# Gate-decay projection as eight narrow fp32 products, with four pieces of work moved between stages

## The edit

The gate-decay unit is taken out of the mixer's list of units (31 become 30, and the places of all others move by one). Its weights are padded to 32 columns, loaded once, multiplied by the norm's gain on VectorE, and used in eight fp32 products of 32 columns on `x` itself, two for each of four column groups; the four partial sums are added by the second product, whose weights are repeated four times. Four pieces are moved: half of the first squares go ahead of the second unit's high part on ScalarE, and the first half of their accumulation ahead of its low part on VectorE; drive power 0 and the read powers move up one tile; the mixer's sum of squares moves to step 5 of the first S5 unit; and in the last feed-forward the low part for the second down unit moves behind the last hidden tile.

```diff
-M1 = {"alow": 0, "s5": 1, "k": 3, "q": 4, "v": 5, ...}
-DRIVE5 = (3, 5, 7, 9)
-PAIR_FIRST = 11
+M1 = {"s5": 0, "k": 2, "q": 3, "v": 4, ...}
+DRIVE5 = (2, 4, 6, 8)
+PAIR_FIRST = 10
...
+            def low_from_dram():
+                sp.wait_ge(read_ready, 1)
+                sp.dma_start(low_raw[:, :], A["win1_alow"]).then_inc(low_in, 16)
...
                         if nb + i == 0:
                             first_high()
+                            first_square(0)
                         else:
                             high(nb + i, 0, UNIT if i < tiles else tiles * P)
                         if nb + i == 1:
-                            first_square()
+                            first_square(KD // 2)
...
+                def a_low():
+                    pe.wait_ge(low_ready, 1)
+                    for r in range(2):
+                        for j in range(4):
+                            at = 4 * r + j
+                            last = pe.matmul(XB[3][F5 * j:F5 * (j + 1), :], low_w[:, at * F5:(at + 1) * F5],
+                                             x[:, at, :], start=r == 0, stop=r == 1)
+                    last.then_inc(alow_out, 1)
...
-                between[1] = {0: [sum_squares], 4: [spread_roots]}
-                between[2][1] = [a_up]
+                between[0][5] = [sum_squares]
+                between[1] = {0: [a_low, spread_roots], 4: [a_up]}
...
-                        unit(nb + i, 0, KD, 1 if i == 0 else 2, uhi, ulo, u_tile if i == 0 else None, between[i])
+                        unit(nb + i, 0, KD, 2, uhi, ulo, u_tile if i == 0 else None, between[i])
...
-                low(nb + 2, it, width)
+                if width:
+                    low(nb + 2, it, width)
...
-                    def up_turn(it, width=UNIT):
-                        for j in range(2):
-                            tile(nb + j, it, 2 * it + j + sum(HALVES[:h]), inv, width)
+                    def up_turn(it, widths_next=(UNIT, UNIT), late=False):
+                        for j, width in enumerate(widths_next):
+                            tile(nb + j, it, 2 * it + j + sum(HALVES[:h]), inv, 0 if late and j else width)
                             split_h(ht[:, (nb + j) % 2, :], 2 * it + j)
+                            if late and j:
+                                low(nb + j + 2, it, width)
...
-                    up_turn(tiles // 2 - 1, tiles * P)
+                    up_turn(tiles // 2 - 1, (tiles * P, tiles * P), tile is conv_tile)
...
+            def gained_low():
+                dve.wait_ge(low_in, 16)
+                gain = vec[:, VECS["mix_norm"]:VECS["mix_norm"] + KD].unsqueeze(2).broadcast_to([P, KD, F5])
+                dve.tensor_tensor(out=low_w[...], in0=low_raw[...], in1=gain, op=ALU.mult).then_inc(low_ready, 1)
...
-                jobs[1, 1] = lambda: drive_power(0)
+                jobs[1, 0] = lambda: drive_power(0)
                 for k in range(STEP5 + 1):
-                    jobs[1, 5 + k] = lambda k=k: read_power(k)
+                    jobs[1, 4 + k] = lambda k=k: read_power(k)
+                jobs[1, 17] = gained_low
...
-                freed(0, tt(out=alow[:, :], in0=bank_of(0, 0), in1=inv_first[:, :], op=ALU.mult))
+                tt(out=alow[:, :], in0=XB[3], in1=inv_first[:, :], op=ALU.mult).then_inc(alow_ready, 1)
...
-            low(1)
             for k in range(KD):
+                if k == KD // 2:
+                    low(1)
                 dve.wait_ge(first_sq, k + 1)
                 then(dve.tensor_tensor(out=acc[:, :], in0=acc[:, :], in1=first_squares[:, k, :], op=ALU.add))
```

More of the change, by code:

```diff
@@ L41 @@
 PAIRS = S // P
-M1 = {"alow": 0, "s5": 1, "k": 3, "q": 4, "v": 5, "r": 7, "gs": 9, "gg": 13, "pgla": 17, "glu": 21,
-      "ps5": 23, "wout": 27}
-M1_UNITS = 31
-DRIVE5 = (3, 5, 7, 9)
-PAIR_FIRST = 11
+M1 = {"s5": 0, "k": 2, "q": 3, "v": 4, "r": 6, "gs": 8, "gg": 12, "pgla": 16, "glu": 20,
+      "ps5": 22, "wout": 26}
+M1_UNITS = 30
+DRIVE5 = (2, 4, 6, 8)
+PAIR_FIRST = 10
 F5 = P // 4
@@ L237, in build @@
         z_hi = put("z_hi", [P, 4, S], F32R, at=at_kb(16))
+        low_raw = put("low_raw", [P, KD * F5], at=at_kb(100))
+        low_w = put("low_w", [P, KD * F5], at=at_kb(101))
         alow = put("alow", [P, S], at=at_kb(100))
@@ L348, in build @@
         aup_out = sem("aup_out")
+        low_in = sem("low_in")
+        low_ready = sem("low_ready")
+        alow_out = sem("alow_out")
+        alow_ready = sem("alow_ready")
         z_neg = sem("z_neg")
@@ L403, in build @@
         ffn_widths = sum(([UNIT] * t + [t * P] * KD for t in HALVES), [])
-        widths = ffn_widths + [D] + 16 * [UNIT] + 10 * [4 * 2 * P] + 4 * [UNIT] + ffn_widths \
+        widths = ffn_widths + 16 * [UNIT] + 10 * [4 * 2 * P] + 4 * [UNIT] + ffn_widths \
             + [A[M2_KIND[i][0] + "2"].shape[-1] for i in range(M2_UNITS)] + ffn_widths
@@ L471, in ffn1 @@
             def ffn1(up, down):
-                jobs = {(0, 1): late_loads, (0, 17): trig_to_dram, (0, 18): drive_from_dram, (1, 5): drive_to_dram,
-                        (1, 6): read_from_dram, (1, 15): read_to_dram, (1, 17): taps_to_dram}
+                jobs = {(0, 1): late_loads, (0, 17): trig_to_dram, (0, 18): drive_from_dram, (1, 4): drive_to_dram,
+                        (1, 5): read_from_dram, (1, 15): read_to_dram, (1, 16): low_from_dram, (1, 17): taps_to_dram}
                 nb = m0 = 0
@@ L489, in mixer1 @@
             def mixer1(nb):
-                src = [A["win1_alow"][0]] + [A["win1"][i] for i in range(16)] \
+                src = [A["win1"][i] for i in range(16)] \
                     + [A["pgla"][i] for i in range(4)] + [A["glu"][i] for i in range(2)] \
@@ L504, in mixer1 @@
                     load(nb + i, 0, src[i], src[i].shape[-1])
-                    if i == 3:
+                    if i == 2:
                         sp.wait_ge(pe_done, nb)
@@ L514, in mixer1 @@
                             sp.dma_start(x_kept[k], x[:, k, :]).then_inc(spilled, 16)
-                    if 4 <= i <= 6:
-                        table(i - 3)
+                    if 3 <= i <= 5:
+                        table(i - 2)
                     if i == M1["glu"]:
@@ L687, in mixer1 @@
             def mixer1(nb):
-                widths = [D] + 16 * [UNIT] + 10 * [4 * 2 * P] + 4 * [UNIT]
+                widths = 16 * [UNIT] + 10 * [4 * 2 * P] + 4 * [UNIT]
                 def bank_of(i, m):
@@ L757, in glu @@
                         a.then_inc(glu_act, 1)
-                jobs = {3: [log_gate], 5: [decays], 8: [decay_rest],
+                jobs = {2: [log_gate], 4: [decays], 7: [decay_rest],
                         M1["r"] + 2: [lambda: silu_r(0)], M1["r"] + 3: [lambda: silu_r(1)]}
@@ L869, in ffn1 @@
                         if nb + i == 1:
-                            first_square()
+                            first_square(KD // 2)
+                            act.wait_ge(vec_in, 16)
+                            act.wait_ge(const_made, 1)
                         if 2 <= i < tiles + 2:
@@ L892, in first_high, with first_square @@
                             .then_inc(piece_hi if q < 3 else w_hi, 1)
-            def first_square():
-                for k in range(KD):
+            def first_square(k0):
+                for k in range(k0, k0 + KD // 2):
                     act.activation(first_squares[:, k, :], x[:, k, :], ACT.Square).then_inc(first_sq, 1)
-                act.wait_ge(vec_in, 16)
-                act.wait_ge(const_made, 1)
             ffn1(ACT.Silu)
@@ L1003, in a_up @@
                     pe.wait_ge(aup_in, 16)
-                    pe.wait_ge(evac[nb % 2], nb // 2 + 1)
+                    pe.wait_ge(alow_ready, 1)
                     for m in range(2):
@@ L1477, in ffn @@
                     nb += KD
+            def gained_low():
+                dve.wait_ge(low_in, 16)
+                gain = vec[:, VECS["mix_norm"]:VECS["mix_norm"] + KD].unsqueeze(2).broadcast_to([P, KD, F5])
+                dve.tensor_tensor(out=low_w[:, :].rearrange("p (k f) -> p k f", k=KD),
+                                  in0=low_raw[:, :].rearrange("p (k f) -> p k f", k=KD), in1=gain,
+                                  op=ALU.mult).then_inc(low_ready, 1)
             def ffn1():
@@ L1996, in mixer1 @@
                 keep_inverse(inv_first)
-                done(0)
+                dve.wait_ge(alow_out, 1)
                 dve.wait_ge(read_out, 16 * 4)
                 dve.wait_ge(taps_out, 16)
-                freed(0, tt(out=alow[:, :], in0=bank_of(0, 0), in1=inv_first[:, :], op=ALU.mult))
+                tt(out=alow[:, :], in0=XB[3], in1=inv_first[:, :], op=ALU.mult).then_inc(alow_ready, 1)
                 dve.memset(state5[0][:, :, :, 0:1], 0.0)
@@ L2176, in lay_out @@
     a["win1"] = tiles(np.concatenate([s5, k, q, v_, r, gs, gg], 1), 2)
-    a["win1_alow"] = tiles(np.pad(low, ((0, 0), (0, P - 16))), 1)
-    a["aup"] = np.pad(g["gla_a_up_w"][0], ((0, P - 16), (0, 0)))
```

(3 more changed lines are left out.)

## What the kernel has to compute

```python
h = h + 0.5 * swiglu(rms_norm(h, ffn1_norm), ffn1_w1, ffn1_w3, ffn1_w2)        # first feed-forward
u = rms_norm(h, mix_norm)
s5_in, q, k, v, r, a_low, g_s5, g_gla = jnp.split(u @ w_in, split_idx, axis=-1)  # first mixer
y_s5 = s5_mixer(s5_in, ...)
# gla_mixer: a_low has 16 columns, w_a_up is 16 x 256
log_a = jax.nn.log_sigmoid(a_low @ w_a_up + b_a_up) / GLA_TAU
...
h = rms_norm_2(x, g_ffn)                                                         # last feed-forward
up = depthwise_conv(h @ w_up, conv_f_w, conv_f_b, FFN_CONV // 2)
act = jax.nn.gelu(up[..., :D_FF_2], approximate=True) * up[..., D_FF_2:]
x = x + act @ w_down
```

## Baseline

| | |
|---|---|
| Median of 3 runs | 1912.34 us (1910.85 to 1914.88) |
| Profiled execution: own time, span | 1913.9 us, 1912.2 us |
| TensorE matmul busy (PE) | 1868.7 us, 98% |
| TensorE weight loads (PEld) | 1491.8 us, 78% |
| VectorE (DVE), ScalarE (ACT) | 1237.5 us, 65%; 535.4 us, 28% |
| Chain that ended last, by engine | PE 68%, issue 20%, DVE 9%, ACT 1% |
| Mean granted TensorE clock | 0.991 of full speed |

### One profiled run, no edit

The page is one execution under the profiler, slowest core; times in us unless marked ns, Lnnn a source line. Parts: engine busy times, 40 slices in busy tenths (PEclk is TensorE's granted clock), DMA queues, the critical chain, the costliest instruction groups (busy, mean ns, idle before and its releaser), DMA issues.

```text
span 1912.2 us, 21585 instructions
## 1 busy us (share of the span) xinstructions
PE 1868.7 (98%) x8628; PEld 1491.8 (78%) x8628; DVE 1237.5 (65%) x1658; ACT 535.4 (28%) x492; POOL 46.4 (2%) x67
## 2 busy tenths in 40 slices
PE   8999999999999999999999999989999999999997
PEld 6888888778878778888888888866678888788875
DVE  6764567757745487443344779958875788736874
ACT  4333222132332222221221111248851122112210
POOL 0000000000000000000000000012200000000000
PEclk9999999999999999999999999999999999999998
DMA  5224341473111332222222224232214322223221
GB/s 189 99 77 141 116 161 63 130 258 122 67 67 45 110 132 82 94 92 89 105 88 85 91 96 147 68 108 88 69 57 147 113 88 88 82 93 110 80 69 71
DMA packets 48133, 195.04 MB, mean 102 GB/s; under 512 B 6720, under 2 KB 15168, under 8 KB 33344
## 3 DMA queue, kind: packets, MB, share of 16 engines
q1 hardware_dynamic: 48064, 194.10, 29.6%
HBM read 181.23 MB, written 12.85 MB: 101 GB/s over the span
## 4 chain that ended last, share of the span: by engine, by line
PE 68%; issue 20%; DVE 9%; ACT 1%; DMA 0%; SPq 0%; DVEq 0%; POOLq 0%; POOL 0%; ACTq 0%
PE bank L915 21%; PE bank L917 21%; PE bank L916 21%; DVE wlo L1255 2%; PE xb L1180 2%; DVE squares L1709 0%; PE xb L1126 0%; DVE win L1638 0%; DMA raw<-in_up 0%; PE bank L1022 0%; PE xb L1116 0%; PE bank L1023 0%; PE bank L1024 0%; PE xb L1134 0%; ACT whi L641 0%
## 5 line engine op out<-in xcount | busy, mean ns | idle before, releaser
L915 PE MATMUL bank<-uhi,whi 128*128 128x512 f32 x1560 | 627.3, 402 | 11.0 <-DVE wlo L2082 7.0
L917 PE MATMUL bank<-uhi,wlo 128*128 128x512 f32 x1560 | 621.1, 398 | 0.0
L916 PE MATMUL bank<-ulo,whi 128*128 128x512 f32 x1560 | 621.1, 398 | 0.0
L641 ACT ACTIVATE whi<-raw 128x2048 fp32r<-128x2048 f32 (+3 forms) x178 | 301.0, 1691 | 1083.6 <-PE bank L917 1049.2
L1255 DVE TENSOR_TENSOR wlo<-raw,whi 128x2048 fp32r<-128x2048 f32 (+3 forms) x178 | 358.9, 2016 | 89.0 <-ACT whi L641 86.2
L915 PEld LDWEIGHTS bank<-uhi,whi 128*128 128x128 f32 x1560 | 295.7, 190 | 84.8 <-issue 9.7
L917 PEld LDWEIGHTS bank<-uhi,wlo 128*128 128x128 f32 x1560 | 295.6, 189 | 72.1
L916 PEld LDWEIGHTS bank<-ulo,whi 128*128 128x128 f32 x1560 | 295.8, 190 | 71.6 <-issue 1.4
L915 PE MATMUL bank<-hhi,whi 128*128 128x512 f32 x528 | 210.2, 398 | 4.4 <-DVE hlo L1308 4.4
L917 PE MATMUL bank<-hhi,wlo 128*128 128x512 f32 x528 | 210.0, 398 | 0.0
L916 PE MATMUL bank<-hlo,whi 128*128 128x512 f32 x528 | 210.0, 398 | 0.0
(11 more groups left out here) (387 smaller groups left out, 1852.1 us busy)
## 6 DMA issues: line engine op xcount, KB each, us to landing
raw<-in_up SPq DMA_DIRECT2D x65, 1024.0 KB, 4.8
raw<-in_win SPq DMA_DIRECT2D x16, 1024.0 KB, 4.8
raw<-in_wout SPq DMA_DIRECT2D x8, 1024.0 KB, 4.8
raw<-in_down1a SPq DMA_DIRECT2D x8, 768.0 KB, 4.4
tab<-tab_kept SPq DMA_DIRECT2D x4, 1536.0 KB, 8.5
raw<-in_down2a SPq DMA_DIRECT2D x8, 768.0 KB, 4.3
raw<-in_down3a SPq DMA_DIRECT2D x8, 768.0 KB, 4.2
raw<-in_down1b SPq DMA_DIRECT2D x8, 640.0 KB, 4.1
```

What stands on the lines that cost most here:

```text
L641: act.activation(whi[s][:, 0:width], raw[s][:, 0:width], ACT.Copy).then_inc(w_hi, 1)
L915: pe.matmul(dst, wh, hi, start=first, stop=False)
L916: pe.matmul(dst, wh, lo, start=False, stop=False)
L917: return pe.matmul(dst, wl, hi, start=False, stop=last)
```

## Expected

TensorE, busy 98% of the span, was taken to bound the kernel; 5 + 1.7 + 3.9 + 2.5 - 0.5 = 12.6 us saved, giving 1899.7 us, range 1895 to 1906.

## Timing with the edit

The kernel now needs 0.73% less time.

The changed kernel takes 1899.80 us (median of 4 runs, 1898.69 to 1900.12), and the kernel before in the same measurement 1913.61 us (1910.85 to 1915.74). The ratio is 0.9927, 95% interval 0.9915 to 0.9939, or 13.8 us less. The span of the profiled execution went from 1912.2 to 1898.1 us. TensorE's mean granted clock is 0.993 of full speed instead of 0.991, and it is still busy 98% of the span.

A forecast was written before the change was run, and what follows sets the result against it.

The forecast's parts named there:

- The start: Before the first sums of squares: 2.1 us of TensorE wait and about 3 us of lost clock saved, 5 in all.
- The taps: At the taps: TensorE's 1.7 us wait for the last read power goes when it is made one tile earlier.
- The gate-decay part: In the mixer: eight narrow overlapping products replace 24 wide ones, saving 3.5 us, plus 0.4 at the sum of squares.
- the way to slower: Narrow products run one after another, 6.9 us instead of 2, and new waits drop the clock: near 1917 us, slower 0.03.
- The drive: After the gate-decay unit: the drive may wait up to 0.5 us for the log gate.
- The last feed-forward: Third feed-forward: moving a weight low part behind the hidden one shortens 4.4 us of waits; 2.5 us saved.

## Looking back

### Why the prediction was right, and which of its steps missed

The main cause of the 13.8 us is that TensorE, the engine that bounds the kernel, was rid of waits and work at four separate places, and of stretches at half clock behind two of the waits. By the starts of the same TensorE work in one trace before and one after, the start won 5.4 us, the taps 1.7, the gate-decay part 4.1 and the last feed-forward 3.4; about 4.4 of these are clock.

- **The start: forecast 5, measured 5.4.** The forecast was that a wait of 2.1 us for the accumulated squares and about 3 us lost to half clock behind it would both go. TensorE's wait went from 2.1 us to none, and the granted clock between 28 and 32 us from 0.50 to 1.00. With the order of the squares put back alone, the wait (2.7 us) and a fall of the clock returned, the roots were spread 4.95 us later than in the change, and the kernel took 1903.04 us. With it put back and the wait filled by nine products whose results nothing reads, the clock stayed at 1.00 and the roots were spread only 2.3 us later. So about 3.1 of the 5.4 us are clock, and the idle time brought it on. Two readings were off without harm: the forecast also put this wait at 2.4 us, which is the longest wait for sums, stands at the end of the last feed-forward and is still there; and the accumulation ends 1.0 us before TensorE needs it, not 0.2.
- **The taps: forecast 1.7, measured 1.7.** TensorE waited 1.7 us for the last read power; one tile earlier, the power is there. From the first spread of the roots to the taps the kernel before takes 306.7 us, and each of the six kernels with the powers a tile earlier 305.0. No run undid this part alone.
- **The gate-decay part: forecast 3.9, measured 4.1.** The forecast was 3.5 us for eight narrow products in place of 24 wide ones (5.6 less about 2, which is nearer 3.6) and 0.4 for a wait at the mixer's sum of squares, which is gone. It rested on narrow fp32 products of different column groups overlapping, as the S5 products of the kernel before do. The eight took 1.85 us. With all eight in one column group they took 6.98 us, near the 6.9 that the forecast gave as the way to slower, and the kernel 1904.33; the form wins only by the overlap. With the wide unit kept and only the moves made, the kernel took 1902.66 us. The Trainium skill, "TensorE: Matmul & The Clock Gate", Part 3 on packing small matmuls, tells the same: products whose outputs lie in different column groups run concurrently, and it gives 2.38 times for three groups. This case's run agrees, with 6.98 / 1.85 = 3.8 times for four.
- **The drive: forecast up to 0.5 lost, measured nothing.** The forecast was that the S5 drive would wait for the log gate, and the sum took the whole 0.5 off. TensorE shows no wait between 380 and 430 us. This step failed.
- **The last feed-forward: forecast 2.5, measured 3.4.** The forecast named the clock dip behind the waits for the hidden low part but gave it no term of its own, and so the term was too small. The waits fell from 4.4 to 2.3 us (1.2 for the hidden low part, 0.7 and 0.4 for the weight low part, where about 0.8 in each half was forecast), so 2.1 us are waits; the other 1.3 are a dip of the clock to half that no longer comes. With the low part put back alone two dips came, and the stretch from the sums to the last spread of the roots took 378.1 us against 375.4 before and 372.0 in the change. What this move is worth is thus 2.1 us of waits and 1.3 to 4.0 us of clock in these two traces.
- **Not forecast: 0.8 us lost in the second mixer**, where nothing was edited. Eight products behind a wait of 5.7 us, at the lower clock, took 6.43 us instead of 5.68; in the seven traces they take from 5.68 to 6.43.

The forecast sum of 12.6 us is 1.2 below the measured 13.8. That the forecast time, 1899.7, came within 0.1 us of 1899.8 is luck: the median of the kernel before was 1.3 us higher when measured again, which is about what the sum lacked. The claim that the parts add is shown to some 1.5 us, the size of one dip of the clock, and no finer.

### What to carry to other kernels

Where TensorE is busy 98% of the span, price a short wait by the granted clock of the stretch behind it as well: at the start 2.3 us of lateness cost 5.4 in the trace before. Small pieces of VectorE and ScalarE work that stand between TensorE and its next operand are worth ordering by when they are needed: here half of the accumulation went into 3.00 us in which VectorE had been idle. A projection of few columns can be cut along its contraction into narrow products spread over the column groups, with the sum left to a product that follows anyway: here eight in four groups took 1.85 us in place of 5.6, and in one group they would have been a loss (6.98). Other numbers of groups were not tried.

### What the runs showed of the hardware

The clock dips are not a fixed property of a place in the program. From the sums ahead of the second mixer to the spread of the roots, the same instructions follow a wait of 0.3 us ahead of the sums (0.6 in the kernel before). Four traces took 9.2 us there, with a stretch near half clock: the kernel before, the change, the change with the squares' order put back and the wait filled, and the change with a single column group. Three took 7.7 us: the change with the squares' order put back, the change with the low part put back, and the kernel before with the moves alone. Waits of 1.8 and 2.7 us brought one dip in the kernel before, behind the shorter one, and two when the low part was put back into the changed kernel. Which timing brings a dip was not found out.

Executions of one and the same kernel differ in this way too: the kernel with the moves alone took 1901.64 and 1901.70 us at a mean granted clock of 0.994, and 1903.62 and 1903.77 at 0.993. A term read from one trace before and one after can thus be off by a dip. The Trainium skill, "TensorE: Matmul & The Clock Gate", says under "What's actually happening" that the number of slow products at a kernel's start varies from run to run; these traces show a like variation in the middle of a kernel, of 1.5 us for the dip ahead of the second mixer.

A change from wide products to narrow ones in four column groups and back cost little: TensorE shows no wait around the eight, and they ended in 1.85 us. An estimate from the 0.87 us of one product in a single group: two rounds of it are 1.74 us, which leaves some 0.1 us for the change and all else.
